# Two attentions worked in pairs of heads instead of single heads

## What was changed

A job is now a pair of heads on one tile. Both score products of a pair (contracted rows 0 to 63 and 64 to 127) are issued next to each other, then both bias products, each head in its own bank; four score banks serve two pairs. The value products of the two heads alternate block by block, into both halves of one bank. TensorE works on scores of pair i, transposes of i-1, values of i-2. VectorE takes both maxima and then both normalisations of the same pair, then the copy out of pair i-2. The work beside goes by pairs in the neighbourhood attention and twice a pair in the window attention.

```diff
--- before.py
+++ after.py
@@ -423,11 +423,22 @@
             for g in range(4):
                 sp.dma_start(raw[:, 2 * g:2 * g + 2, :], src[:, 2 * g:2 * g + 2, :]).then_inc(s_w[g], 16)
-        def attention(tag, jobs, qT, kT_of, v_of, bias_of, sink_of, prob, probT, pool_beside, act_beside, act_after, dve_beside, bias_ready=None, dve_after=None, pe_after=None, pe_beside=None, sp_beside=None):
+        def attention(tag, pairs, qT, kT_of, v_of, bias_of, sink_of, prob, probT, pool_beside, act_beside, act_after, dve_beside, bias_ready=None, pe_beside=None, sp_beside=None):
             s_s, s_m, s_e, s_n, s_t, s_tc, s_o, s_oc = (sem(f"{tag}_{x}") for x in
                 ("scores", "max", "exp", "probs", "probs_turned", "turned_copied", "pv", "pv_copied"))
-            nm, rs, ri, sk = small[:, 32:35], small[:, 35:38], small[:, 38:41], small[:, 41:44]
-            n_jobs = len(jobs)
+            nm, rs, ri, sk = (small[:, a:a + 4] for a in (32, 36, 40, 44))
+            n_pairs = len(pairs)
+            def lo_of(i):
+                return 0 if pairs[i][0] < 2 else 256
+            def score_bank(i, part):
+                return bank[2 * (i % 2) + part]
+            def column(v, i, part):
+                a = 2 * (i % 2) + part
+                return v[:, a:a + 1]
             with nc.Block() as block:
                 if sp_beside:
                     @block.sync
@@ -440,115 +451,117 @@
                 @block.tensor
                 def _(pe):
-                    def scores(j):
-                        tile, c, part = jobs[j]
-                        a = 64 * part
-                        if j >= 3:
-                            pe.wait_ge(s_e, j - 2)
+                    def scores(i):
+                        tile, c = pairs[i]
+                        lo = lo_of(i)
+                        for part in range(2):
+                            a = 64 * part
+                            if i >= 2:
+                                pe.wait_ge(s_e, 2 * (i - 2) + part + 1)
+                            mm = pe.matmul(score_bank(i, part)[:, lo:512], qT[a:a + 64, c, tile * P:tile * P + P], kT_of(c)[a:a + 64, lo:512],
+                                           start=True, stop=(tile >= 2))
+                            if tile >= 2:
+                                mm.then_inc(s_s, 1)
                         if tile < 2:
                             if bias_ready:
                                 pe.wait_ge(*bias_ready)
-                            pe.matmul(bank[j % 3][:, :], qT[a:a + 64, c, tile * P:tile * P + P], kT_of(c)[a:a + 64, :], start=True, stop=False)
-                            pe.matmul(bank[j % 3][:, 0:256], ident, bias_of(tile, c, part), start=False, stop=True).then_inc(s_s, 1)
-                        else:
-                            pe.matmul(bank[j % 3][:, 256:512], qT[a:a + 64, c, tile * P:tile * P + P], kT_of(c)[a:a + 64, 256:512],
-                                      start=True, stop=True).then_inc(s_s, 1)
-                    def turn(j):
-                        tile = jobs[j][0]
-                        pe.wait_ge(s_n, j + 1)
-                        if j >= 2:
-                            pe.wait_ge(s_tc, j - 1)
-                        for b in range(0 if tile < 2 else 2, 4):
-                            mm = pe.transpose(bank[3 + j % 2][:, b * P:b * P + P], prob[:, j % 3, b * P:b * P + P], ident)
-                        mm.then_inc(s_t, 1)
-                    def pv(j):
-                        tile, c, part = jobs[j]
-                        pe.wait_ge(s_tc, j + 1)
-                        if j >= 4:
-                            pe.wait_ge(s_oc, j // 2 - 1)
-                        blocks = range(0 if tile < 2 else 2, 4)
+                            for part in range(2):
+                                pe.matmul(score_bank(i, part)[:, 0:256], ident, bias_of(tile, c, part), start=False, stop=True).then_inc(s_s, 1)
+                    def turn(i):
+                        for part in range(2):
+                            pe.wait_ge(s_n, 2 * i + part + 1)
+                            if i:
+                                pe.wait_ge(s_tc, 2 * (i - 1) + part + 1)
+                            for b in range(lo_of(i) // P, 4):
+                                mm = pe.transpose(bank[4 + part][:, b * P:b * P + P], prob[:, i % 2, part, b * P:b * P + P], ident)
+                            mm.then_inc(s_t, 1)
+                    def pv(i):
+                        tile, c = pairs[i]
+                        pe.wait_ge(s_tc, 2 * i + 2)
+                        if i:
+                            pe.wait_ge(s_oc, i)
+                        blocks = range(lo_of(i) // P, 4)
                         for b in blocks:
-                            mm = pe.matmul(bank[5 + (j // 2) % 2][64 * part:64 * part + 64, 0:P], v_of(b, c, part),
-                                           probT[:, j % 2, b * P:b * P + P], start=(b == blocks[0]), stop=(b == 3), skip_group_check=True)
+                            for part in range(2):
+                                mm = pe.matmul(bank[6][64 * part:64 * part + 64, 0:P], v_of(b, c, part),
+                                               probT[:, i % 2, part, b * P:b * P + P], start=(b == blocks[0]), stop=(b == 3), skip_group_check=True)
                         mm.then_inc(s_o, 1)
-                    for j in range(n_jobs + 3):
-                        if j < n_jobs:
-                            scores(j)
-                        if 2 <= j < n_jobs + 2:
-                            turn(j - 2)
-                        if j >= 3:
-                            pv(j - 3)
-                        if pe_beside and j < n_jobs:
-                            pe_beside(pe, j)
-                    if pe_after:
-                        pe_after(pe)
+                    for i in range(n_pairs + 2):
+                        if i < n_pairs:
+                            scores(i)
+                        if 1 <= i <= n_pairs:
+                            turn(i - 1)
+                        if i >= 2:
+                            pv(i - 2)
+                        if pe_beside and i < n_pairs:
+                            pe_beside(pe, i)
                 @block.vector
                 def _(dve):
                     link = linker(dve, "dve")
-                    def maximum(j):
-                        lo = 0 if jobs[j][0] < 2 else 256
-                        dve.wait_ge(s_s, j + 1)
+                    def maximum(i, part):
+                        v = column(nm, i, part)
+                        dve.wait_ge(s_s, 2 * i + part + 1)
                         if sink_of:
-                            link(dve.tensor_reduce(nm[:, j % 3:j % 3 + 1], bank[j % 3][:, lo:512], AX.X, ALU.max))
-                            dve.tensor_scalar(nm[:, j % 3:j % 3 + 1], nm[:, j % 3:j % 3 + 1], sink_of(*jobs[j][1:]), -1.0,
-                                              ALU.max, ALU.mult).then_inc(s_m, 1)
+                            link(dve.tensor_reduce(v, score_bank(i, part)[:, lo_of(i):512], AX.X, ALU.max))
+                            dve.tensor_scalar(v, v, sink_of(pairs[i][1], part), -1.0, ALU.max, ALU.mult).then_inc(s_m, 1)
                         else:
-                            dve.tensor_reduce(nm[:, j % 3:j % 3 + 1], bank[j % 3][:, lo:512], AX.X, ALU.max, negate=True).then_inc(s_m, 1)
-                    def normalise(j):
-                        lo = 0 if jobs[j][0] < 2 else 256
-                        m = j % 3
-                        dve.wait_ge(s_e, j + 1)
+                            dve.tensor_reduce(v, score_bank(i, part)[:, lo_of(i):512], AX.X, ALU.max, negate=True).then_inc(s_m, 1)
+                    def normalise(i, part):
+                        r, inv = column(rs, i, part), column(ri, i, part)
+                        dve.wait_ge(s_e, 2 * i + part + 1)
                         if sink_of:
-                            link(dve.tensor_tensor(rs[:, m:m + 1], rs[:, m:m + 1], sk[:, m:m + 1], ALU.add))
-                        link(dve.reciprocal(ri[:, m:m + 1], rs[:, m:m + 1]))
-                        dve.tensor_scalar(prob[:, m, lo:512], prob[:, m, lo:512], ri[:, m:m + 1], None, ALU.mult).then_inc(s_n, 1)
-                    def copy_o(j):
-                        tile, c, _ = jobs[2 * j]
-                        dve.wait_ge(s_o, 2 * j + 2)
-                        dve.tensor_copy(catT[:, c, tile * P:tile * P + P], bank[5 + j % 2][:, 0:P]).then_inc(s_oc, 1)
-                    for j in range(n_jobs + 5):
-                        if j < n_jobs:
-                            maximum(j)
-                        if 1 <= j <= n_jobs:
-                            normalise(j - 1)
-                        if j < n_jobs:
-                            dve_beside(dve, j)
-                        if j >= 5 and j % 2 == 1:
-                            copy_o((j - 5) // 2)
-                    if dve_after:
-                        dve_after(dve)
```

(79 more changed lines are left out.)

## What the kernel has to compute

```python
def neighbourhood_attention(q, k, v, kc, vc, rpb):      # 8 heads of 64; 256 latent + 256 context tokens
    ...                                                 # bias from rpb, -1e30 outside the window
    s_loc = jnp.einsum('bhrqd,bhrkd->bhrqk', qg, kg).astype(F32) * scale + bias
    s_ctx = jnp.einsum('bhrqd,bhcd->bhrqc', qg, kc).astype(F32) * scale
    p = jax.nn.softmax(jnp.concatenate([s_loc, s_ctx], axis=-1), axis=-1).astype(v.dtype)
    ...                                                 # values weighted by p

def context_attention(qc, kc, vc, sink=None):           # context queries see the 256 context keys only
    ...

def window_attention(q, k, v, kc, vc, sink):            # 8 query heads on 2 key heads, window of 128
    ...
    s_sink = jnp.broadcast_to(sink.astype(F32)[None, :, :, None, None, None], s_ctx.shape[:-1] + (1,))
    p = jax.nn.softmax(jnp.concatenate([s_loc, s_ctx, s_sink], axis=-1), axis=-1).astype(v.dtype)
    ...
```

## Baseline

| what | value |
|---|---|
| time, median of 3 runs | 2355.48 us (2353.79 to 2359.32) |
| profiled execution: own time, span | 2355.57 us, 2353.8 us |
| mean granted TensorE clock | 0.959 |
| TensorE matmul busy over the span | 2169.2 us (92%) |
| VectorE, ScalarE busy | 1443.2 us (61%), 1125.7 us (48%) |
| neighbourhood attention, first short score product | 268.03 us |
| neighbourhood attention, first long score product | 308.9 us |
| neighbourhood attention, last transposes begin | 359.02 us |
| window attention, first and last maximum with its sink | 1157.2 us, 1215.8 us |

### Its profile

One profiled execution on the slowest core, in us unless ns is written; L12 is line 12 of the kernel. 1 busy time (PEld: TensorE's weight loads), 2 busy tenths in 40 slices (PEclk: granted clock), 3 DMA queues, 4 the chain that ended last, 5 costly groups with the idle time before them and its releaser, 6 DMA issues. The chain is left out here.

```text
span 2353.8 us, 27901 instructions
## 1 busy us (share of the span) xinstructions
PE 2169.2 (92%) x11070; PEld 1752.1 (74%) x11070; DVE 1443.2 (61%) x1437; ACT 1125.7 (48%) x1254; POOL 210.4 (9%) x219
## 2 busy tenths in 40 slices
PE   4999899898699999989877899999999999999994
PEld 2667458898588888879555778888878787888883
DVE  3642254544742323353475488888888888888894
ACT  3211243121342222253143477777777776777773
POOL 0100100424110000010342100000000000000001
PEclk8999999999899999999888799999999999999997
DMA  8576302000327442323003399999999999999994
GB/s 309 215 286 248 147 1 70 1 1 1 108 63 260 125 125 72 121 76 91 0 1 107 127 353 371 373 372 377 376 355 376 364 377 357 368 373 367 375 367 163
DMA packets 246378, 507.17 MB, mean 215 GB/s; under 512 B 11999, under 2 KB 80792, under 8 KB 239848
## 3 DMA queue, kind: packets, MB, share of 16 engines
q1 hardware_dynamic: 242791, 491.17, 58.1%
q0 software_dynamic: 3456, 14.16, 1.6%
HBM read 485.34 MB, written 19.96 MB: 215 GB/s over the span
## 5 line engine op out<-in xcount | busy, mean ns | idle before, releaser
L134 DVE TENSOR_TENSOR arena_r<-arena,arena_r 128x2048 fp32r<-128x2048 f32 (+2 forms) x456 | 927.0, 2048 | 343.0 <-ACT arena_r L130 341.9
L130 ACT ACTIVATE arena_r<-arena 128x2048 fp32r<-128x2048 f32 (+2 forms) x456 | 778.4, 1721 | 327.0 <-DMA arena<-in_moe_w 240.2
L2381 PE MATMUL bank<-arena_r,gate_rows_r 128*128 128x512 f32 x896 | 352.1, 393 | 0.0
L139 PE MATMUL bank<-hT_r,arena_r 128*128 128x512 f32 (+2 forms) x688 | 263.3, 383 | 15.2 <-DVE arena_r L134 12.6
L2379 PE MATMUL bank<-arena_r,arena_r 128*128 128x512 f32 x672 | 267.5, 398 | 0.3 <-DVE arena_r L134 0.3
L2380 PE MATMUL bank<-arena_r,arena_r 128*128 128x512 f32 x672 | 262.0, 390 | 0.0
L140 PE MATMUL bank<-catT_r,arena_r 128*128 128x512 f32 (+2 forms) x688 | 261.0, 379 | 0.0
L141 PE MATMUL bank<-hT_r,arena_r 128*128 128x512 f32 (+2 forms) x688 | 260.7, 379 | 0.0
L2381 PEld LDWEIGHTS bank<-arena_r,gate_rows_r 128*128 128x128 f32 x896 | 170.1, 190 | 36.8
L2410 PE MATMUL bank<-arena_r,hT_r 128*128 128x512 f32 x448 | 177.9, 397 | 14.9 <-DVE catT_r L2503 14.5
L2412 PE MATMUL bank<-arena_r,catT_r 128*128 128x512 f32 x448 | 174.6, 390 | 0.0
(11 more groups left out here) (378 smaller groups left out, 3144.7 us busy)
## 6 DMA issues: line engine op xcount, KB each, us to landing
arena<-in_moe_w SPq DMA_DIRECT2D x336, 1024.0 KB, 6.0
gate_rows<-in_ada_w SPq DMA_DIRECT2D x40, 1024.0 KB, 7.7
arena<-in_ffn_w SPq DMA_DIRECT2D x44, 512.0 KB, 5.2
arena<-in_ev_w_in SPq DMA_DIRECT2D x14, 1024.0 KB, 5.4
arena<-in_ffn_w SPq DMA_DIRECT2D x11, 1024.0 KB, 4.9
arena<-in_od_w_in SPq DMA_DIRECT2D x9, 1024.0 KB, 5.4
arena<-in_ada_w SPq DMA_DIRECT2D x8, 1024.0 KB, 17.3
expert_rows_in<-ada_bias_rows SPq DMA_DIRECT2D x8, 1024.0 KB, 7.1
```

The lines of the kernel that those rows point to most:

```text
L130: return act.activation(rounded(hi), v, ACT.Copy)
L134: return dve.tensor_tensor(rounded(v), v, rounded(hi).bitcast(F32), ALU.subtract)
L139: pe.matmul(acc, xh_, wh_, start=start, stop=False)
L2381: mm = pe.matmul(out_bank, lo, wh[:, k, :], start=False, stop=(kk == KD - 1))
```

## Expected

The prediction took TensorE to bound the neighbourhood attention's long jobs and VectorE to keep the window attention nearly always busy. Savings of 14 + 9 + 1 = 24 us gave 2331 us, with a range of 2319 to 2345 us.

## Timing with the edit

Faster: a run takes 1.3% less time than it did.

The changed kernel takes 2330.07 us (median of 4 runs, 2325.45 to 2331.54) where the kernel before takes 2354.64 us. The ratio is 0.9871, with a 95% interval of 0.9828 to 0.9914: about 25 us faster. The profiled execution took 2330.8 us with a span of 2329.0 us; its mean granted TensorE clock is 0.959, as before.

The account below looks back on a forecast made before the run.

Parts of the forecast that it names:

- TensorE bounds the long jobs: Neighbourhood attention, long jobs: TensorE is the limit, a steady job taking it 3.1 us without a gap while VectorE waits.
- Halves overlap as the conditioning products on 32-column parts do: Neighbourhood attention: if products on different array halves overlap likewise, a long pair falls from 6.3 to 4.2 us.
- A long pair at 4.5 us, saving 14 us: Neighbourhood attention, long half: a pair taken at 4.5 us instead of 6.3 us, 8 pairs saving about 14 us.
- VectorE and ScalarE hide behind TensorE at about 3 us a pair: Neighbourhood attention, long pairs: both engines need about 3 us a pair, so the same-turn normalisation hides behind TensorE.
- The short half gives 9 us: Neighbourhood attention, short half, 41 us before: 9 us saved, bounded by VectorE's gate arithmetic and the mask on GpSimd.
- pairs that run ahead of the wait for a conditioning weight: Short half: three pairs instead of three jobs come ahead of a 4.7 us wait; part of the 9 us.
- cheaper pairs: Short half: pairs cost less than before; part of the 9 us, with no size of its own.
- The window attention gives 1 us: Window attention, VectorE nearly always busy: about 1 us of gain left after a new wait in each pair.
- The wait for scores ahead of the maxima: Window attention: VectorE's waiting for TensorE before its maxima, of which only 5.1 us can be removed.
- The wait for the exponential in the same turn: Window attention: a wait in each pair, a few tenths of a us, standing against the gain.
- The shorter drain: Window attention: a shorter drain, with the last convolution steps behind the normalisation, helps leave about 1 us of gain.
- Later stages pass the gain on: Stages after the two attentions start after these blocks, so the whole 24 us gain reaches the end.

## Review

### Why the prediction came out right, and where its steps were off

The main cause of the 25 us is that neighbouring matmuls on different halves of TensorE's array run at the same time, in a stage that TensorE bounds: two heads of a long job, which took TensorE 6.27 us, take 4.02 us. With pairs, four score banks and the same-turn normalisation kept, but TensorE working head by head so that no such neighbours are left, two heads took 6.27 us again and the kernel 2358.25 us, ratio 1.0002 (0.9966 to 1.0038) to the kernel before. Two things beside the overlap lengthened that kernel's profiled execution: TensorE ran at half clock for 14.8 us of the neighbourhood attention's long half, which cost about 7.4 us by estimate, and the window attention took 3.7 us longer than with the change. Less the 7.4 us, the long half took 54.8 us, against 36.6 us with the change and 53.7 us before it.

**TensorE bounds the long jobs: right.** A steady job filled 3.14 us without a gap, and after the change a pair of heads fills 4.02 us, again without one.

**Halves overlap as the conditioning products on 32-column parts do: right.** That eight records on four column parts take no longer than two of one product was evidence for column parts only; for row halves it was carried over, and held. The two score products of a pair take 1.06 us, where one took 1.05 us, and sixteen value records 1.03 us, where eight took 1.02 us. With only the score products moved apart the long half of the neighbourhood attention grew from 36.6 to 46.1 us. The Trainium skill, TensorEngine Tiling (Array Packing), section Key Properties, says that different tiles can load weights and multiply in parallel, and its section Theoretical Speedup gives up to 2 times for a dimension of 64 or less. By that rule, the trace agrees: the factor here is 2.0 for the scores (two times 1.05 us against 1.06 us) and 2.0 for the values.

**A long pair at 4.5 us, saving 14 us: mis-sized.** The prediction added up 4.2 us and held back 0.3 us a pair, lest short value products be limited by their issue. They were not: 16 records of 128 columns passed in 1.03 us, 64 ns each. Bias and transposes of two heads took 0.96 and 0.97 us instead of the 1.08 and 1.06 us put down for them. The pair took 4.02 us and the long half gave 17.1 us.

**VectorE and ScalarE hide behind TensorE at about 3 us a pair: right.** They were busy 3.3 and 2.8 us of each 4.0 us. It is close: by these numbers, another 0.7 us a pair saved on TensorE would make VectorE the limit; no run tried it.

**The short half gives 9 us: size right, reason only in part.** It gave 8.2 us. The prediction credited pairs that run ahead of the wait for a conditioning weight, and cheaper pairs. Cheaper pairs hold: TensorE was busy there for 24.3 us instead of 34.3 us, and for 32.3 us when no neighbours on different halves were left (the short half then took 37.8 us). The shorter wait holds only in part: the wait for the weight fell from 4.7 to 3.4 us, but waits of 1.9 us for VectorE and 2.8 us for ScalarE came behind it, and TensorE's idle time rose from 6.6 to 8.3 us. What the wider spacing of the conditioning does is to keep it at that: with two conditioning steps beside each pair TensorE was idle for 14.7 us, and the short half took 42.5 us. The same spacing given to the old single-head kernel brought only 1.8 us. How much of these two results is the clock stays open: its mean in the short half was 0.76 and 0.87, against 0.90 with the change.

**The window attention gives 1 us: missed in sign, by little.** It took 73.8 us instead of 73.2 us. TensorE's busy time fell there from 62.9 to 44.7 us and brought nothing, because VectorE had hardly a gap: in 50 us from the middle of the stage it was busy for 48.4 us before and 47.2 us after. The wait for scores ahead of the maxima was the 5.1 us that could go; it fell only to 3.8 us. The wait for the exponential in the same turn brought 1.4 us, and VectorE's own work rose by 2.4 us, 1.3 us of it in the normalisation, with 631 ns instead of 553 ns a time. The shorter drain didn't show as a gain.

**Later stages pass the gain on: right.** Between the attentions the time is 790.5 us against 790.7 us, and behind the second one 1129.1 us against 1127.4 us. The total hit within 1 us of 2331 us owes something to terms that cancel: 3 us too little in the long half, 1 us too much in the short half, 1.6 us too much in the window attention.

### What to carry to other kernels

Where TensorE is the limit and a product uses half of its rows or half of its columns, put products on the two halves next to each other in the instruction stream; alternate them one by one, and keep full-array work from between them. Do it in the stage that TensorE bounds: the same edit, with 18 us less TensorE work, brought nothing in the stage that VectorE bounds. After it, look at how the work beside was spaced by the old loop, for the loop's step has doubled: with that work put back to its old spacing the short half took 42.5 us instead of 32.6.

### What the runs showed of the hardware

- Float32 products of 64 rows by 512 columns, two records each, overlap fully on the two row halves: four records in 1.06 us against 1.05 us for two.
- Full alternation isn't needed for a short run: four records on one column half and then four on the other took 0.59 us, the same as alternating. Eight and then eight took 1.51 us, against 1.03 us alternating and about 2.04 us when other work lay between. Why the overlap reaches only so far across the group stays open.
- Keeping bias products between score products cost 1.24 us a pair, more than the 1.04 us of lost overlap. A bias product on the whole array took 0.63 us when a half-row product followed and 0.54 us when a transpose did, so a half-row product behind it cost about 0.1 us more than a transpose here. The Trainium skill, TensorEngine Tiling (Array Packing), section Key Properties, says that changing the tiling mode drains TensorE. The trace agrees in direction, with this 0.1 us.
- With TensorE working head by head, a wait of 2.35 us was followed by a granted clock of 0.56 and 0.50 for 21 us, the lower of the two levels (1.2 GHz), in which the 512-column score product took 2.00 us instead of 1.05 us. In the changed kernel a wait of 2.76 us at nearly the same point was followed by 0.52 for 3 us and 0.87 for 2 us, and then by the full clock. Of these 21 us the 14.8 us in the long half alone cost about 7.4 us by estimate, more than the wait that they followed. Why the low clock lasted so much longer in the one kernel than in the other, no run shows.
